# Halo output projection in four column groups with a LayerNorm of its own, another buffer rotation, later output-weight loads

### What does this kernel compute?

```python
h = jnp.einsum("btd,de->bte", x, w_in)                  # 1024 -> 4608
y_a = a_bg * causal_depthwise_conv(a_cg * a_v, conv_a_w, conv_a_b) * silu(a_z)          # width 3
u_b = causal_depthwise_conv(b_v * sigmoid(b_g), conv_b_w, conv_b_b)                     # width 31
y_b = silu(layer_norm(u_b, ln_b_g, ln_b_b)) * silu(b_z)
p = multiscale_causal_pool(c_u)                         # windows 2, 4, 8, 16
y_c = (einsum(p, pool_w) + pool_b) * pool_scale * silu(c_z)
out = jnp.einsum("bte,ed->btd", concatenate([y_a, y_b, y_c]), w_out)   # 1536 -> 1024
x = layer_norm(DEEPNORM_ALPHA * x + out, ln_g, ln_b)    # ALPHA = (2 * DEPTH) ** 0.25
```

### Which lines change?

The halo chunk gets a path of its own: the 1024 output columns are split into four groups of 256, which lie on the four groups of 32 partitions of one bank; residual, LayerNorm parameters and an averaging matrix are loaded in that layout, and the mean and the mean square of the four groups are combined by one matmul. The rotation of mixer A's input buffers uses two places instead of three in the first group of every unit (before: of the first unit alone). In the third unit the output weights are loaded in the last two groups of mixer A, two for each tile, instead of one for each tile of all four.

```diff
@@ -307,6 +307,7 @@
     par_d = nc.dram_tensor("params", [NL, 128, 4 * NPAR], F32, kind="ExternalInput").ap()
     lnbc_d = nc.dram_tensor("lnbc", [NL, 128, 2048], F32, kind="ExternalInput").ap()
     ident_d = nc.dram_tensor("ident", [128, 128], F32, kind="ExternalInput").ap()
+    avg_d = nc.dram_tensor("avg", [128, 128], F32, kind="ExternalInput").ap()
     w4_d = nc.dram_tensor("w4", [NL, 128, 128], F32, kind="ExternalInput").ap()
     dmask_d = nc.dram_tensor("dmask", [128, 32], F32, kind="ExternalInput").ap()
     aux_d = nc.dram_tensor("aux", [128, 17], F32, kind="ExternalInput").ap()
@@ -624,7 +625,7 @@
             return take(Z_UB + 1088 * rot("ub", 3), BF16, 544, 2)
 
         def new_ua(u, g):
-            i = rot("ua0", 2) if (u, g) == (0, 0) else rot("ua", 3)
+            i = rot("ua0", 2) if g == 0 else rot("ua", 3)
             return take((Z_UA, Z_UA + 2056, Z_UB)[i], F32, 514, 2)
 
         def new_cu():
@@ -998,6 +999,7 @@
         wanted = set()
 
         FREE_XT = len(chunks) - 3
+        R_hl = mk("hl", 9)
         R_far = [mk("far%d_" % i, 2) for i in range(3)]
 
         def home(s):
@@ -1015,7 +1017,17 @@
                     for b in blocks(0, HALO + TB):
                         for k in range(8):
                             inherit(r, R_xT[b][k])
-            if li == 0:
+            if xi is None:
+                for q in range(4):
+                    rows = slice(32 * q, 32 * q + 32)
+                    P.add("sp", lambda e, q=q, rows=rows: e.dma_start(out=ap[rows, 0:256], in_=xin[tok:tok + n, 256 * q:256 * q + 256]),
+                          writes=[R_hl[2 * q]], dma=True, cost=0.5, land=0.2)
+                    P.add("sp", lambda e, q=q, rows=rows: e.dma_start(
+                        out=ap[rows, 256:768].rearrange("p (a d) -> p a d", a=2),
+                        in_=lnbc_d[0].rearrange("p (a d) -> p a d", a=2)[rows, :, 256 * q:256 * q + 256]),
+                          writes=[R_hl[2 * q + 1]], dma=True, cost=0.5, land=0.2)
+                P.add("sp", lambda e: e.dma_start(out=ap[:, 768:896], in_=avg_d), writes=[R_hl[8]], dma=True, cost=0.5, land=0.2)
+            elif li == 0:
                 P.add("sp", lambda e: e.dma_start(out=ap[0:n], in_=xin[tok:tok + n, :]), writes=res, dma=True, cost=0.5, land=1.8)
             else:
                 P.add("sp", lambda e: e.dma_start(out=ap, in_=x1_d[xi]), reads=[R_x1[xi]], writes=res, dma=True, cost=0.5, land=1.8)
@@ -1023,8 +1035,91 @@
         tr = [0]
         tr_in = [0]
 
+        def p2_halo(s):
+            u, tok, n, xi = chunks[s]
+            off = tok
+            St, Rr = home(s)
+            Rr = Rr + R_hl
+            xr, ga, be = St[:, 0:256], St[:, 256:512], St[:, 512:768]
+            avg, st4, c2 = St[:, 768:896], St[:, 896:902], St[:, 902:904]
+            mvq, mq, sdq = St[:, 904:906], St[:, 906:908], St[:, 908:910]
+            R_s, R_q = Res("hs"), Res("hq")
+            bk = {}
+            p2left[u] = p2left.get(u, 0) + 12
+
+            def mm(idx):
+                ec = EC_ORDER[idx]
+                if idx == 0:
+                    ck.until(lambda: loads[0] > s)
+                    bk[0] = main_bank(2)
+                ck.until(lambda: (u, ec, 0) in ydone)
+                p2left[u] -= 1
+                Po = bk[0]
+                for q in range(4):
+                    o = P.add("pe", lambda e, q=q: e.matmul(
+                        Po.ap[32 * q:32 * q + 32, 0:256], lhsT=yb_t[:, ec, off:off + 32], rhs=wo_t[:, ec, 256 * q:256 * q + 256],
+                        start=(idx == 0), stop=(idx == 11), tile_position=(0, 32 * q)),
+                        reads=[R_y[ec][b] for b in blocks(off, n)] + [R_wo[ec]], writes=Po.res if (idx, q) in ((0, 0), (11, 3)) else [],
+                        cost=mmc(256) / 4)
+                if idx == 11:
+                    spawn(o.fin, chain())
+
+            def small(fn, reads, writes):
+                return P.add("dve", fn, reads=reads, writes=writes, cost=0.2).fin
+
+            def chain():
+                Po = bk[0]
+                f = stt(xr, xr, ALPHA, Po.ap[:, 0:256], ALU.mult, ALU.add, Rr + Po.res, [Rr[0]], psum=True)
+                Po.free()
+                yield f
+                f = small(lambda e: e.bn_stats(out=st4, in_=xr), [Rr[0]], [R_s])
+                yield f
+                f = small(lambda e: e.bn_aggr(out=mvq, in_=st4), [R_s], [R_q])
+                yield f
+                small(lambda e: e.tensor_copy(out=c2[:, 0:1], in_=mvq[:, 0:1]), [R_q], [R_s])
+                f = small(lambda e: e.scalar_tensor_tensor(out=c2[:, 1:2], in0=mvq[:, 0:1], scalar=mvq[:, 0:1], in1=mvq[:, 1:2],
+                                                           op0=ALU.mult, op1=ALU.add), [R_q], [R_s])
+                yield f + 0.5
+                Pm = yield from new_bank()
+                o = P.add("pe", lambda e: e.matmul(Pm.ap[:, 0:2], lhsT=avg, rhs=c2, start=True, stop=True), reads=Rr[1:] + [R_s],
+                          writes=Pm.res, cost=0.3)
+                yield o.fin
+                f = small(lambda e: e.tensor_copy(out=mq, in_=Pm.ap[:, 0:2]), Pm.res, [R_q])
+                Pm.free()
+                yield f
+                f = small(lambda e: e.scalar_tensor_tensor(out=mq[:, 1:2], in0=mq[:, 0:1], scalar=mq[:, 0:1], in1=mq[:, 1:2],
+                                                           op0=ALU.mult, op1=ALU.subtract), [R_q], [R_q])
+                yield f
+                f = act(sdq[:, 0:1], mq[:, 1:2], AF.Sqrt, [R_q, R_eps], [R_s], scale=-1.0, bias=eps_t[:, 0:1])
+                f = max(f, stt(xr, xr, mq[:, 0:1], ga, ALU.subtract, ALU.mult, Rr + [R_q], [Rr[0]]))
+                yield f
+                f = small(lambda e: e.reciprocal(out=sdq[:, 1:2], in_=sdq[:, 0:1]), [R_s], [R_s])
+                f = stt(xr, xr, sdq[:, 1:2], be, ALU.mult, ALU.add, Rr + [R_s], [Rr[0]])
+                yield f
+                f = act(p2b_t[:, s % 2, 0:256], xr, AF.Identity, [Rr[0], R_aux], [R_p2b[s % 2]], scale=aux_t[:, 0:1])
+                chunk_done[s] = True
+                spawn(f + 1.0, call(lambda: load_Rb(s + NRB)))
+                yield f + 0.2
+                yield lambda: tr[0] == tr_in[0]
+                tr_in[0] += 1
+                for j in range(2):
+                    o = P.add("pe", lambda e, j=j: e.transpose(out=pT_t[:, j, :], in_=p2b_t[:, s % 2, 128 * j:128 * j + 128],
+                                                               identity=idb_t[:]),
+                              reads=[R_p2b[s % 2], R_idb], writes=[R_pT], cost=0.06)
+                yield o.fin
+                a, w = XT_TILES[0]
+                dst = xT_t[:, 8 * a:8 * (a + w)].rearrange("p (q j t) -> p q j t", q=4, j=2)[:, :, :, tok - a:tok - a + 32]
+                src = pT_t[:, 0:2, :].rearrange("p j (q t) -> p q j t", q=4)
+                for j in range(2):
+                    act(dst[:, :, j, :], src[:, :, j, :], AF.Copy, [R_pT], [r for b in blocks(tok, n) for r in R_xT[b]], psum=True)
+                tr[0] += 1
+
+            return [lambda idx=idx: mm(idx) for idx in range(12)]
+
         def p2_chunk(s, final):
             u, tok, n, xi = chunks[s]
+            if xi is None:
+                return p2_halo(s)
             li, blk = UNITS[u]
             off = tok - blk * (HALO + TB)
             pp = s % 2
@@ -1144,10 +1239,7 @@
                 assert tok + n <= a + w
                 dst = xT_t[:, 8 * a:8 * (a + w)].rearrange("p (k t) -> p k t", k=8)[:, :, tok - a:tok - a + n]
                 xw = [r for b in blocks(tok, n) for r in R_xT[b]]
-                if xi is None:
-                    act(dst, pT_t[:, :, 0:n], AF.Identity, [R_pT, R_aux], xw, scale=aux_t[:, 0:1], psum=True)
-                else:
-                    act(dst, pT_t[:, :, 0:n], AF.Copy, [R_pT], xw, psum=True)
+                act(dst, pT_t[:, :, 0:n], AF.Copy, [R_pT], xw, psum=True)
                 tr[0] += 1
 
             return [lambda h=h, idx=idx: mm(h, idx) for h in range(2) for idx in range(12)]
@@ -1237,8 +1329,9 @@
                     if u == 0 and g >= 2:
                         for ec in range(2 * (nt * (g - 2) + t), 2 * (nt * (g - 2) + t) + 2):
                             load_wo(li, ec)
-                    elif u == 2:
-                        load_wo(li, nt * g + t)
+                    elif u == 2 and g >= 2:
+                        load_wo(li, 2 * (nt * (g - 2) + t))
+                        load_wo(li, 2 * (nt * (g - 2) + t) + 1)
                     A_step(u, g, t, tiles)
 
             for kind, g in unit_order(u):
@@ -1318,7 +1411,7 @@
     dmask = np.repeat(np.eye(32, dtype=np.float32), 4, axis=0)
     return dict(w4=w4.reshape(NL, 128, 128), dmask=dmask, w_in_r=w_in_r, w_out_r=w_out_r, pool_w_r=pool_w_r,
                 params=params.reshape(NL, 128, 4 * NPAR), lnbc=lnbc,
-                ident=np.eye(128, dtype=np.float32))
+                ident=np.eye(128, dtype=np.float32), avg=np.tile(np.eye(32, dtype=np.float32), (4, 4)) / 4)
 
```

### What did one profiled run look like?

One profiled execution on the slowest core, in us unless ns is written; L12 is line 12 of the kernel. 1 busy time (PEld: TensorE's weight loads), 2 busy tenths in 40 slices (PEclk: granted clock), 3 DMA queues, 4 the chain that ended last, 5 costly groups with the idle time before them and its releaser, 6 DMA issues.

```text
span 807.7 us, 16527 instructions; the slowest of 8 cores (802.9 to 807.7 us)
## 1 busy us (share of the span) xinstructions
PE 785.7 (97%) x5379; PEld 416.7 (52%) x5379; DVE 491.6 (61%) x767; ACT 394.7 (49%) x646; POOL 305.3 (38%) x380
## 2 busy tenths in 40 slices
PE   7999999999999999999999989999999999999994
PEld 6566666654444444445555546666444444444442
DVE  1232368976565588456655638966556554897467
ACT  1222476554545785354555558435434347544431
POOL 4120168662100156347111017745601112773294
PEclk9999999999999999999999989999999999999998
DMA  8988789989666753754675669895557766532023
GB/s 119 164 150 162 175 113 159 156 118 195 157 140 164 176 120 53 93 75 80 154 160 123 171 139 182 120 143 80 81 147 165 179 155 192 88 53 40 1 87 122
DMA packets 59315, 104.04 MB, mean 129 GB/s; under 512 B 7232, under 2 KB 28224, under 8 KB 58720
## 3 DMA queue, kind: packets, MB, share of 16 engines
q0 software_dynamic: 29088, 61.26, 46.8%
q1 hardware_dynamic: 30144, 41.72, 18.7%
HBM read 116.52 MB, written 16.78 MB: 165 GB/s over the span
## 4 chain that ended last, share of the span: by engine, by line
PE 80%; DVE 7%; issue 4%; DMA 4%; ACT 2%; POOL 1%; SPq 0%; DVEq 0%; ACTq 0%; POOLq 0%
PE ps L555 49%; PE ps L1047 21%; PE ps L708 7%; DMA wrg<-w_in_r 3%; DVE mem L590 2%; DVE mem L585 2%; ACT mem L581 2%; DVE mem L772 1%; DMA mem<-mem 1%; PE pT L1139 1%; PE ps L947 1%; DVE mem L927 1%; PE ps L752 1%; PE ps L738 1%; DVE xT L590 1%
## 5 line engine op out<-in xcount | busy, mean ns | idle before, releaser
L555 PE MATMUL ps<-xT,wrg 128*128 128x384 bf16 (+6 forms) x2816 | 520.4, 340 | 4.8 <-ACT mem L581 3.7
L555 PEld LDWEIGHTS ps<-xT,wrg 128*128 128x128 bf16 x2816 | 272.3, 98 | 231.9 <-issue 17.9
L581 ACT ACTIVATE mem<-ps 128x512 f32<-128x512 f32 (+12 forms) x284 | 131.8, 485 | 173.7 <-PE ps L555 130.0
L1047 PE MATMUL ps<-wo,yb 128*128 128x512 bf16 (+1 forms) x792 | 184.3, 379 | 0.1
L585 POOL TENSOR_TENSOR yb<-mem 128x384 bf16<-128x384 f32 (+3 forms) x120 | 127.7, 1069 | 136.8 <-ACT mem L581 63.2
L496 POOL DMA_DIRECT2D wrg<-w_in_r x144 | 80.3, 560 | 205.5 <-PE ps L555 114.6
L1047 PEld LDWEIGHTS ps<-wo,yb 128*128 128x128 bf16 (+1 forms) x792 | 77.1, 98 | 89.9 <-issue 2.2
L581 ACT ACT_TABLE_LOAD x70 | 89.8, 1283 | 55.5 <-DVE mv L1085 42.0
L581 ACT ACTIVATE mem<-mem,par 128x384 f32<-128x384 f32 (+3 forms) x80 | 57.6, 728 | 80.2 <-DVE mem L585 74.8
L590 DVE SCALAR_TENSOR_TENSOR Rb<-Rb,ps 128x512 f32<-128x512 f32 (+1 forms) x60 | 41.1, 685 | 80.2 <-PE ps L1047 80.2
L590 DVE SCALAR_TENSOR_TENSOR mem<-mem,par 128x384 f32<-128x384 f32 (+3 forms) x80 | 65.2, 815 | 15.4 <-ACT mem L581 11.2
(11 more groups left out here) (61 smaller groups left out, 411.6 us busy)
## 6 DMA issues: line engine op xcount, KB each, us to landing
wrg<-w_in_r POOLq DMA_DIRECT2D x144, 256.0 KB, 6.2
mem<-mem SPq DMA_DIRECT2D x64, 135.0 KB, 3.5
Rb<-xin SPq DMA_DIRECT2D x16, 512.0 KB, 6.6
x1s<-Rb POOLq DMA_DIRECT2D x16, 512.0 KB, 3.7
Rb<-x1s SPq DMA_DIRECT2D x13, 512.0 KB, 5.4
mem<-mem SPq DMA_DIRECT2D x64, 103.0 KB, 5.6
wo<-w_out_r POOLq DMA_DIRECT2D x24, 256.0 KB, 8.7
out<-Rb POOLq DMA_DIRECT2D x8, 512.0 KB, 3.4
```

The source lines that it names most:

```text
L555: o = P.add("pe", lambda e, kk=kk: e.matmul(bk.ap[:, 0:N], lhsT=wrg_t[:, s, kk, :], rhs=xT(kk, tok0, N), start=(kk == 0), stop=(kk == 7)), ...
L581: return P.add("act", lambda e: e.activation(out=out, in_=in_, func=func, **kw), reads=reads, writes=writes, cost=cost).fin
L1047: o = P.add("pe", lambda e: e.matmul(Po.ap[0:n, :], lhsT=yb_t[:, ec, off:off + n], rhs=wo_t[:, ec, h * 512:(h + 1) * 512], start=(idx == 0 ...
```

### How fast was the old version?

| what | value |
|---|---|
| time, median of 3 runs (lowest to highest) | 808.9 us (808.68 to 809.27) |
| profiled execution: its time, its span (slowest core, core 3) | 809.2 us, 807.7 us |
| spans of cores 0 to 7, us | 804.1, 804.5, 804.1, 807.7, 804.1, 802.9, 804.6, 803.5 |
| TensorE busy (PE) | 785.7 us, 97% |
| VectorE (DVE), ScalarE (ACT), GpSimd (POOL) busy | 61%, 49%, 38% |
| chain of waits, by engine | PE 80%, DVE 7%, issue 4%, DMA 4%, ACT 2% |
| casting DMA queue (weights) | 61.26 MB, 46.8% of 16 engines' span |
| one longest piece of DMA in the chain of waits | a copy mem<-mem, 9.35 us from 471.31 us |

### What did the forecast say?

TensorE, busy 97% of the span, sets the time. Core 1's 804.5 less 4.0 (halo) and 1.7 (stall) gives 798.8; with 1.5 between span and time and a little remaining wait, 801.0 us, range 799.0 to 804.8.

### What happened to the run time?

New time over old: 0.9898, so faster.

The kernel takes 800.4 us (median of 4 runs, 800.3 to 801.43) where the kernel before took 808.79 us: a ratio of 0.9898, with a 95% interval from 0.9884 to 0.9911. That is 8.4 us less.

What follows compares the result with a forecast made beforehand.

Steps and rivals of the forecast that it cites:

- Halo matmuls: Halo chunk: 24 matmuls of 512 columns, about 5.4 us, become 48 of 256, about 1.4 us; 4.0 us gained on every core.
- the convolution's pace: Depthwise convolution already runs four column groups side by side, 32 matmuls of 512 columns in 1.84 us; gives about 1.4 us.
- the longer chain of small steps on other engines: New halo path: the longer chain of small VectorE steps was claimed not to be on the path.
- Stall and half clock at mixer A of the third unit: Start of the third unit's gated convolutions: 3.74 us stall plus half clock vanish, about 6.3 us on core 3.
- about 1.7 us: Same stall on the other cores: gain read from core 5, which stalls only 1.69 us and keeps its clock.
- What ends the stall: Third unit: first tile gets another buffer, output weights move away from the DMA copy; together about 6.3 us on core 3.
- The sum: Core 3 goes from 807.7 to about 797.4 us; a core like core 1 becomes slowest at 798.8; time 801.0 us.
- a little for a remaining wait: Small unstated allowance for a remaining wait of the convolution, added with 1.5 us between span and time to reach 801.0 us.
- The risk named: Output-weight loads ask about 194 GB/s against 162; TensorE may wait some 5 us, giving about 811 us; slower 0.03.

### Why was the prediction right?

The main cause of the 8.4 us is TensorE time gone from two separate stretches: 4.0 us of halo matmuls on every core, and a wait with half clock (granted clock 0.50, 1.2 GHz) behind it at the start of mixer A in the third unit, which cost 2.9 us on average and 6.5 us on the core that was slowest. The sum of 10.5 us on that core is more than the time fell by, because another core is now the slowest.

*Halo matmuls.* Forecast: 24 matmuls of 512 columns that use 32 output partitions, about 5.4 us, become 48 of 256 columns in four column groups, about 1.4 us; with fewer transposes 4.0 us on every core. Measured: 1.66 us, a bit more than the convolution's pace gave, and 4.03 us on average (4.0 to 4.1 on each core) over the whole stretch from the second unit to mixer A of the third (297.61 to 293.58 us). Without the new halo path every kernel needed 297.61 us there, with it 293.6. The gain passes through because TensorE has no idle time over 0.2 us in that stretch; the longer chain of small steps on other engines is therefore not on the path. By the pace from start to start the four groups run 3.3 times as fast as the old form. The Trainium skill, "TensorE: Matmul & The Clock Gate", section "Measured speedup vs the span model", gives 2.38 times for three column groups at 512 columns; the 3.3 for four groups here is in line with it.

*Stall and half clock at mixer A of the third unit.* Forecast: 3.74 us of waiting and about 2.6 us at half clock vanish on core 3, about 1.7 us on the others. Measured from the first matmul of that stage to a fixed later one: 22.33 to 15.87 us on core 3, 6.46 us gained; 1.8 to 3.0 us on six others; 4.0 us on core 0, which had fallen to half clock as well, though it waited only 2.28 us. So the "about 1.7 us" was too small: it was read from core 5 and put on all, and four of these seven cores gained 2.0 us or more.

*What ends the stall.* Forecast: the other buffer, and the weights moved away from the copies, together. The cause held: in the kernel before, the copies (L678) of mixer B's shifted operand on core 3 were still reading the shared place when ScalarE was to write the first tile of mixer A there, and ScalarE waited 5.8 us for them:

```profile
L678 SPq DMA_DIRECT2D mem<-mem x4: 543/960/1285, 468.2 to 471.3; - x4
...
who waited for it (us, times):
  DVE mem L597: 7.3, 1
  ACT mem L581: 5.8, 1
...
DMA to landing us min/median/max: 8.2/9.7/10.4
```

TensorE then waited for ScalarE, 3.74 us. On all eight cores, and again on all eight with the new halo path alone, TensorE's wait was ScalarE's less 2.05 to 2.06 us: for that long TensorE had other work.

Beyond the forecast, the runs showed that either edit is enough to end the stall. It needs two things at once: the tile's first buffer lies where DMA copies are still reading, and those copies land late. With the rotation alone the kernel took 804.3 us, although the copies were as late as before (up to 10.9 us from issue to landing); the convolution behind then waited at most 1.17 us in one piece and took at most 1.9 us longer. With the later weights alone it took 804.9 us: the buffer was still the shared one, but the copies landed within 7.3 us instead of 10.4, and TensorE's wait was gone. With both it took 804.4 us, no less. Beside the new halo path either one was enough as well: 800.25 us with the rotation, 801.4 us with the later weights, where the kernel before took 807.5 us in the same session. The weights are issued by GpSimd and the copies by SyncE, and still the ones hold up the others: moving the weights alone shortened the copies from 8.1 to 5.3 us on average. The Trainium skill, "DMA: Bandwidth & Descriptors", section "Issuing engines are not separate DMA queues", says that transfers from different engines run on the same 16 DMA engines and interleave; the landing times agree.

*The sum.* Forecast: core 3 stops being the slowest, another core ends at about 798.8 us of span, 801.0 us of time with a little for a remaining wait. Measured: 798.8 us on core 6, 800.4 us; there was no remaining wait. That the span agrees to the tenth is luck: it was reckoned for core 1, which ended at 796.6 us. Core 6 ended last because it reached the second unit late, at 175.25 us, and core 1 had been as late in the trace that the forecast was read from (175.14 us). The halo and the stall were treated as independent gains, which holds only if the stall goes. With the new halo path alone the kernel fell by only 2.3 us, to 806.7: TensorE came 4 us earlier, the copies landed only 3 us earlier, its wait rose from 2.26 to 3.57 us on average, and seven cores instead of two then lost over 1.4 us at half clock.

*The risk named.* Twelve output weights beside eight input weights in some 27 us were said to ask for more than the casting queue moves, which could make TensorE wait. Busy time by stretches on core 6 after the change (the stretch and its length, then TensorE, weight loads, VectorE, ScalarE, GpSimd, then TensorE's clock, DMA share, GB/s):

```profile
490.00:505.00 15.00, 15.00 (x107) 10.24 (x105) 14.10 (x19) 8.81 (x15) 11.25 (x15) 1.00 0.57 77
505.00:520.00 15.00, 15.00 (x105) 10.04 (x104) 12.77 (x26) 6.46 (x13) 12.94 (x18) 1.00 1.06 142
520.00:535.00 15.00, 15.00 (x99) 9.56 (x98) 10.52 (x22) 5.82 (x14) 7.82 (x12) 1.00 1.06 167
535.00:560.00 25.00, 25.00 (x170) 16.34 (x168) 15.29 (x29) 15.11 (x40) 13.51 (x18) 1.00 0.72 110
```

The DMA engines are indeed full from 505 to 535 us, yet TensorE is busy in every microsecond. The nine weight slots that the kernel loads ahead were enough.

What stays open: the time after the stage differed between the kernels by up to 1.5 us on average (313.2 to 314.7). It was longest, 314.7 us, in the two kernels that combine the old rotation with the later weights, and in both TensorE waits 0.95 to 1.11 us for VectorE in the pooling of the fourth unit on every core, where the whole change has no wait. So the two edits are interchangeable at the stall, but in these traces not behind it. What makes VectorE late there is not shown, and the other differences follow no edit.

### What carries over to other kernels?

Where one engine is busy nearly all the time, read a stall from all cores and add the half-clock time behind it: a wait of 3.7 us cost 6.5 here. A wait that needs a shared place and a late transfer goes away if either goes, so try the two edits apart before counting both. And shortening the work ahead of a stall whose end is set by transfers can give only part back until the stall itself is removed: 2.3 of 4.0 us here.

### What did the hardware show that was not expected?

The length of a wait alone did not tell whether the clock falls: before the change core 0 waited 2.28 us and then ran at half clock (granted clock 0.50 in its convolution, which took 2.75 us instead of 1.48), while core 2 waited 2.81 us and core 6 2.36 us and both kept 2.4 GHz (granted clock 1.00, 1.48 us). With the new halo path alone a wait of 2.63 us cost core 1 another 1.7 us (granted clock 0.50 in the eight matmuls behind it), one of 2.71 us cost core 6 only 0.2 (1.00).
